# Projection groups of a decoder layer in another order: own keys first, key copies on ScalarE, squares one group later, conditioning chunks parted

### What is the reference?

```python
def decoder_layer(x, c, attend, p, lam, lam_init):
    mod = (jax.nn.silu(c) @ p['w_ada'] + p['b_ada'])[:, None, :]
    sh1, sc1, g1, sh2, sc2, g2 = jnp.split(mod, N_MOD, axis=-1)
    h = rmsnorm(x) * (1 + sc1) + sh1
    m, k, v, vs = mix_tokens(h, attend, p, lam, lam_init)
    x = x + g1 * m
    h = rmsnorm(x) * (1 + sc2) + sh2
    x = x + g2 * hier_moe(h, p)
    return x, k, v, vs
...
def mix_tokens(h, attend, p, lam, lam_init):
    z = h @ p['w_in']                 # 1024 -> 2560: q, k, v, u, vs, 512 columns each
...
    o = attend(q, k, v, lam)          # differential attention, 4 heads, causal, relative bias
    o = rmsnorm(o, p['g_subln']) * (1.0 - lam_init)
    vs = layernorm(vs.reshape(B, T, N_SG_GROUPS, SG_CH), p['g_sg_ln'], p['b_sg_ln'])
    sg = u.reshape(B, T, N_SG_GROUPS, SG_CH) * spatial_gate(vs, p['w_s'], p['b_s'])
    return merged @ p['w_o'], k, v, vs     # merged: o and sg side by side
```

### Which lines change?

Within a group, the two row matmuls of the own keys come first and the gate's rows (with layer norm) after them; the first two `norm_blk` stay with the gate's rows, the last two move to the value rows. The partner's keys are evicted by ScalarE instead of VectorE, and the own turned keys in one ScalarE operation instead of two. `norms` is called for the group before, one call behind each value tile and one behind each query half; those of group 7 stand after the loop. Of the two conditioning chunks of a group the first moves to the middle, and loads run two chunks ahead instead of one, with chunk 5 asked for before the first group. The weight copies of groups 1 to 3 are two instead of four, and in the attention there is one every 10 units instead of every 12.

```diff
-                if n >= 4 and n + 1 < 12:
-                    ada_load(n + 1)
+                if n >= 4 and n + 2 < 12:
+                    ada_load(n + 2)
...
             for n in range(4):
                 ada(n)
+            ada_load(5)
             xload(0)
...
                 for j in range(2):
                     bk = nextbank()
+                    rows_mm(bk, hT, 512, j)
+                    P.copy('dve', k16s[j], bk[:])
+                    stage_out(kp[t0 + j * 128:t0 + (j + 1) * 128, :], bk)
+                for j in range(2):
+                    bk = nextbank()
                     rows_mm(bk, hT, 2048, j)
                     ln_groups(bk[:], 128, vlbs[j])
                     norm_blk(g + 1, j)
-                for j in range(2):
-                    bk = nextbank()
-                    rows_mm(bk, hT, 512, j)
-                    P.copy('dve', k16s[j], bk[:])
-                    stage_out(kp[t0 + j * 128:t0 + (j + 1) * 128, :], bk)
-                    norm_blk(g + 1, 2 + j)
                 for hh in range(2):
                     bk = nextbank()
                     cols_mm(bk, hT, 512 + hh * 256, 256)
-                    P.copy('dve', KT[:, hh * 2:hh * 2 + 2, q0 + 256:q0 + 512], bk[:].rearrange("p (h t) -> p h t", h=2))
+                    P.act(KT[:, hh * 2:hh * 2 + 2, q0 + 256:q0 + 512], bk[:].rearrange("p (h t) -> p h t", h=2), AF.Copy)
...
-                    P.act(KT[:, :, q0 + j * 128:q0 + (j + 1) * 128], pKT[:, j * 512:(j + 1) * 512].rearrange("p (h t) -> p h t", h=4), AF.Copy)
-                prepass(2 if g else 0, KT[:, 3, q0:q0 + 256])
+                P.act(KT[:, :, q0:q0 + 256].rearrange("p h (j t) -> p h j t", j=2),
+                      pKT.rearrange("p (j h t) -> p h j t", j=2, h=4), AF.Copy)
+                if g:
+                    prepass(1 if g < 4 else 2, KT[:, 3, q0:q0 + 256])
                 for j in range(4):
                     bk = nextbank()
                     rows_mm(bk, hT, 1024, j)
-                    P.copy('dve', VS[:, g * 4 + j, :, 0:128], bk[:].rearrange("p (h c) -> p h c", h=4))
                     if j < 2:
                         stage_out(vp[t0 + j * 128:t0 + (j + 1) * 128, :], bk)
+                        norm_blk(g + 1, 2 + j)
+                    P.copy('dve', VS[:, g * 4 + j, :, 0:128], bk[:].rearrange("p (h c) -> p h c", h=4))
+                    if g:
+                        norms(KT, q0 - 512 + j * 128, (g - 1) * 16 + j * 4)
+                if g < 4:
+                    ada(4 + 2 * g)
                 for hh in range(2):
...
+                    if g:
+                        norms(QT, t0 - 256 + hh * 128, 128 + (g - 1) * 8 + hh * 4)
+                if g:
+                    prepass(1 if g < 4 else 2, QT[:, 3, t0:t0 + 256])
...
-                prepass(2 if g else 0, QT[:, 3, t0:t0 + 256])
...
-                for j in range(4):
-                    norms(KT, q0 + j * 128, g * 16 + j * 4)
-                for j in range(2):
-                    norms(QT, t0 + j * 128, 128 + g * 8 + j * 4)
                 if g < 4:
-                    ada(4 + 2 * g)
                     ada(5 + 2 * g)
 
+            for j in range(4):
+                norms(KT, 7 * 512 + j * 128, 7 * 16 + j * 4)
+            for j in range(2):
+                norms(QT, 14 * 128 + j * 128, 128 + 56 + j * 4)
...
-                if j % 12 == 11:
+                if j % 10 == 9:
                     prepass(1)
```

### What did one profiled run look like?

The page is one execution under the profiler, slowest core; times in us unless marked ns, Lnnn a source line. Parts: engine busy times, 40 slices in busy tenths (PEclk is TensorE's granted clock), DMA queues, the critical chain, the costliest instruction groups (busy, mean ns, idle before and its releaser), DMA issues.

```text
span 2099.1 us, 31571 instructions; the slowest of 8 cores (2053.6 to 2099.1 us)
## 1 busy us (share of the span) xinstructions
PE 1293.3 (62%) x10432; PEld 739.4 (35%) x10432; DVE 1000.9 (48%) x2139; ACT 720.1 (34%) x1017; POOL 387.8 (18%) x422
## 2 busy tenths in 40 slices
PE   2466555666757777767775776576426788888100
PEld 0233233333436446436533543233113334434000
DVE  1234333444446546646655777674442223222476
ACT  1222121222137547547643653142201122222232
POOL 1000000000012222223232333000011222222331
PEclk8677777878779888888886777698658999999655
DMA  9926677577649877787788766279637878654684
GB/s 164 178 69 108 122 120 118 100 121 111 97 149 238 226 229 226 225 248 221 213 244 222 219 193 193 76 167 194 137 112 260 287 276 277 224 171 167 220 291 169
DMA packets 85267, 387.41 MB, mean 185 GB/s; under 512 B 15858, under 2 KB 28863, under 8 KB 64244
## 3 DMA queue, kind: packets, MB, share of 16 engines
q0 software_dynamic: 51744, 290.76, 56.7%
q1 hardware_dynamic: 33364, 94.65, 13.8%
HBM read 494.89 MB, written 105.42 MB: 286 GB/s over the span
## 4 chain that ended last, share of the span: by engine, by line
PE 35%; DMA 24%; DVE 21%; issue 11%; ACT 7%; SPq 1%; DVEq 1%; POOL 0%; ACTq 0%; POOLq 0%
PE pb L131 30%; DMA s_A<-wbscr,s_A 7%; PE pb L135 5%; DMA s_A<-w_ada 4%; DVE s_W L174 3%; DVE s_W L163 3%; DVE s_A L163 3%; DMA s_A<-cache_k,s_xn 3%; DMA s_A<-cache_v,s_xn 3%; DMA x1scr<-s_W 3%; ACT s_A L146 2%; DMA s_W<-h2scr,s_A 2%; DVE s_A L169 2%; ACT s_W L146 2%; DVE s_W L160 1%
## 5 line engine op out<-in xcount | busy, mean ns | idle before, releaser
L131 PE MATMUL pb<-s_A,s_W 128*128 128x129 bf16 (+2 forms) x4024 | 681.3, 322 | 173.3 <-DMA s_A<-wbscr,s_A 50.8
L131 PEld LDWEIGHTS pb<-s_A,s_W 128*128 128x128 bf16 (+1 forms) x4024 | 335.6, 107 | 505.7 <-issue 337.0
L146 ACT ACTIVATE s_W<-pb,s_cst 128x1024 bf16<-128x1024 f32 (+1 forms) x288 | 303.3, 1066 | 209.2 <-PE pb L131 188.1
L146 ACT ACTIVATE s_A<-pb 128x512 f32<-128x512 f32 (+3 forms) x195 | 141.0, 731 | 308.7 <-PE pb L131 250.3
L146 ACT ACTIVATE s_W<-pb 128x512 bf16<-128x512 bf16 (+2 forms) x178 | 106.1, 597 | 385.6 <-PE pb L131 286.0
L135 PE MATMUL pb<-s_idb,s_W 128*128 128x128 bf16 x1668 | 143.0, 237 | 147.9 <-ACT s_A L146 70.3
L131 PE MATMUL pb<-s_W,s_A 128*128 128x256 bf16 (+2 forms) x1088 | 188.6, 311 | 38.5 <-DVE s_W L174 33.2
L174 DVE CAST s_W<-s_A 128x2048 bf16<-128x2048 f32 x128 | 156.5, 1224 | 87.3 <-PE pb L131 40.0
L131 PE MATMUL pb<-s_A 64*128 64x256 bf16 (+3 forms) x1314 | 168.4, 311 | 18.2 <-DVE s_A L160 18.0
L135 PEld LDWEIGHTS pb<-s_idb,s_W 128*128 128x128 bf16 x1668 | 116.5, 107 | 173.4 <-issue 160.4
L163 DVE TENSOR_TENSOR s_W<-s_W,pb 128x512 bf16<-128x512 f32 x48 | 33.0, 688 | 238.8 <-PE pb L135 228.5
(11 more groups left out here) (168 smaller groups left out, 1389.0 us busy)
## 6 DMA issues: line engine op xcount, KB each, us to landing
wbscr<-w_exp POOLq DMA_DIRECT2D x64, 768.0 KB
yscr<-s_W SPq DMA_DIRECT2D x48, 512.0 KB, 7.7
s_xt<-xp SPq DMA_DIRECT2D x32, 512.0 KB, 3.5
s_A<-w_ada POOLq DMA_DIRECT2D x12, 1024.0 KB
s_A<-xp SPq DMA_DIRECT2D x16, 512.0 KB, 5.4
x1scr<-s_W SPq DMA_DIRECT2D x16, 512.0 KB, 6.9
s_A<-x1scr SPq DMA_DIRECT2D x16, 512.0 KB, 6.5
yp<-s_A SPq DMA_DIRECT2D x16, 512.0 KB, 2.8
```

The source lines that it names most:

```text
L131: return self._add('pe', 'c', lambda e: e.matmul(out, lhsT, rhs, start=start, stop=stop, **kw), [lhsT, rhs], [out])
L146: return self._add('act', 'c', lambda e: e.activation(out, in_, func, bias=bias, scale=scale, **kw), rd, [out, accum_out])
```

### How long did it take before?

| what | us |
|---|---|
| median of three runs | 2104.15 (2099.95 to 2117.84) |
| the profiled execution | 2100.63 |
| its slowest core's span | 2099.1 |
| TensorE busy in the span | 1293.3 (62%) |
| VectorE, ScalarE, GpSimd busy | 1000.9, 720.1, 387.8 |

### What was expected?

The prediction took no engine to be full in the projection groups, with TensorE waiting for latencies. Gains of 22 and 68 us, less charges of 8, 4 and 15 us, gave 63 us: 2041 us, range 2012 to 2070.

### What happened to the run time?

Run time went down by 1.3%.

The changed kernel takes 2077.36 us (median of 10 runs, 2068.67 to 2108.79), the kernel before in the same comparison 2104.61 us. The ratio is 0.9866, with a 95% interval of 0.9834 to 0.9898: faster by about 27 us, where 63 us were forecast. The ratios in this document leave out runs in which the cores of one die show a lower granted clock and take longer; medians and ranges hold every run. The profiled execution took 2071.49 us, and its slowest core spans 2069.2 us.

The account below looks back on a forecast made before the run.

Parts of the forecast that it names:

- Keys first and merged eviction: Projection groups: TensorE's waits of 8.5 and 3.1 us for the turned keys would go, 11.6 us a group.
- The squares behind the value tiles: Projection groups: new TensorE waits behind value tiles, about 5 us for each of the first two, 1.4 otherwise; 13 us a group.
- the old squares: Projection groups of the kernel before: one tile passing back and forth made the squares cost 8.1 us a group.
- 22 us of gain for groups 4 to 7: Groups 4 to 7 would each go from about 50 to 44.5 us, 22 us in all.
- The 3 us for the gate product: Ahead of the old squares: some 3 us a group saved, its VectorE work now overlapping the next group's keys.
- Groups 0 to 3: Loading conditioning two ahead: groups 1 to 3 from 70 to about 54 us, group 0 to about 50; together 68 us.
- The charges: Costs set against the 90 us of gains: trailing squares 8 us, earlier chunk 5 load 4 us, attention weight copies 15 us.
- The squares after the loop: After the last group: the trailing squares would cost 8 us.
- Asking for chunk 5 before the first group: At the start, where DMA is full: the earlier load would cost 4 us.
- Five more weight copies in the attention: Attention: 24 copies held gathers back near 5 us each before; five more were charged 15 us.

### Why was the prediction wrong: the gain of the new order went into a new wait?

The forecast was 2041 us with a range of 2012 to 2070; 2077.4 us were measured. The direction was right and the size was not.

**Main cause of what was measured.** The change gained 27 us because the conditioning chunks, loaded two ahead instead of one and used further apart, no longer hold TensorE up. The chain before had three steps of 28.55, 26.70 and 26.94 us for `w_ada` in groups 1 to 3, in which TensorE stood still for 12.6, 10.9 and 2.2 us; after there is none. With only the conditioning part and the fewer, later weight copies put into the kernel before, the time was 2087.2 us against 2107.6 us, ratio 0.9904 (0.9869 to 0.9939), and the whole change has 0.9866 (0.9834 to 0.9898). So some three quarters of the gain come from there, a share that these intervals leave rough. Earlier loads, the chunk in the middle and the fewer copies were not tried apart. The trace speaks for the loads: from the issue of chunk 8's load to its first matmul the changed kernel has 51.7 us (189.01 to 240.70 us), more than the 28.55 us that the longest such load took before.

**Keys first and merged eviction: right.** The forecast said that TensorE's two waits for the turned keys, 8.5 and 3.1 us a group, would go and groups 4 to 7 fall to 44.5 us. The waits went. With the squares put back at the end of their group and the rest kept, groups 4 to 6 took 44.2 to 44.5 us. That this kernel's 2041.1 us is the forecast of the whole change is luck: group 0 took 67.9 us in it, where 50 were forecast.

**The squares behind the value tiles: the step that failed.** The forecast put TensorE's wait for the squares, spread behind the value tiles of the next group, at 13 us a group. It measured 18.7 us: 8.71 us at the first value tile and 4.28 at the second where 5 and 5 were set, 1.27 at each of the next two where 1.4 was set, and 1.50 and 1.67 at the query tiles, where nothing was set. So 19.7 us of waits (8.5, 3.1 and 8.1 for the old squares) were exchanged for 18.7 us, and groups 4 to 6 went from 51.2, 51.2 and 51.9 to 50.8, 50.9 and 52.3 us, where the forecast had 22 us of gain for groups 4 to 7. The forecast's own terms do not give its 5.5 us a group either: 11.6 + 8.1 + 3 - 13 is 9.7. The 3 us for the gate product were counted twice, for that product stands inside the 8.1 us (the longest single wait, 4.6 us, covers it); without them the terms give 6.7 us, and with the measured wait 1.0 us. The squares' place is worth 32 us of the whole kernel (2041.1 us with them back at the group's end at a ratio of 0.9714, against 0.9866). By the groups' lengths this gain lies in groups 4 to 7 and in the 7.9 us after the loop; in groups 1 to 3 it was at most 2.5 us each, and group 0 got 10 us longer. Without the squares of groups 0 to 6, and without their work, it took 2005.9 us.

**Why the first wait is 8.7 us.** In the trace VectorE works in program order, and the first square stands behind two layer norms, three row norms and the value copy. Calling the third and fourth row norm behind the squares cut the first two waits to 6.82 and 2.02 us and the kernel to 2053.8 us. These two row norms are thus a part of it, not most; the rest was not parted. At the two query tiles the trace names ScalarE as what the square waited for, 6.4 us in two waits. The program's tracking compares plain address ranges, and a strided slice over all heads covers this group's eviction too, so a square of the last group waits for a copy that it does not read. That these ranges cause the wait was read from the code and the trace, not tried.

**Groups 0 to 3: 68 us forecast, 44.8 us measured.** This is the second miss, 23 us, and about as large as that in groups 4 to 7. Groups 1 and 2 took 53.9 and 54.1 us, where 54 were forecast; that is luck in part, for the squares' wait was there too, 17.9 us instead of 13. Group 3 took 68.8 us: it computes chunks 10 and 11, TensorE works 44.33 us in it against 36.64 us in group 1, and it waits another 4.3 us for the chunks' sums. The forecast did not set it apart, though it was the longest group before, too (73.3 us). Group 0 took 57.9 us for 50: its first chunk now stands in the middle, where TensorE waited 14.2 us, ended by the 9.47 us load of the bias row `b_ada`, issued at 114.89 us behind the row loads. The chunk's weights were there, its small companion was not.

**The charges.** The squares after the loop cost 7.9 us of waits (8 forecast). Asking for chunk 5 before the first group was charged with 4 us, but the start was not held back: TensorE began the first group at 90.66 us against 91.49. Five more weight copies in the attention were charged with 15 us; it grew by 8.2 us in the mean of the cores, and by 6.9 us in the kernel that shares only the conditioning and copy part. The 15 us did not follow from their own basis, some 5 us a copy, which gives 24 us. Smaller charges hid some 10 us of the two misses.

**The clock.** In group 5 of the changed kernel, after the waits of 8.71 and 4.28 us, eight matmuls of 512 columns took 3.57 us; after one of 1.27 us they took 1.89 us. The granted clock was 0.50 in both slow tiles and 1.00 in the third, the levels of 1.2 and 2.4 GHz; ahead of the long wait, from 380 to 387 us, it had been 1.00. By the Trainium skill, "TensorE: Matmul & The Clock Gate", section "What's actually happening", "the default state is throttled, and activity releases the throttle"; the trace agrees, with 3.57 us behind a stop and 1.89 us once work had gone on. The length of the last stop does not settle it: with the two row norms behind the squares, a tile behind 2.02 us took 2.60 us, and the next, behind only 1.28 us, took 3.57 us at a granted clock of 0.50. The two slow tiles cost 2 x (3.57 - 1.89) = 3.4 us a group. It is no large extra loss against the other orders, for they pay it behind their own stops: with the squares at the group's end, the two 256-column tiles behind a stop of 3.93 us took 5.09 us together instead of the usual 3.66 us. Over the whole group 5 TensorE was busy for 31.5 us before, 32.1 us after and 32.4 us with the squares at the end.

### What carries over to other kernels?

A small matmul whose input comes from another engine should not stand ahead of a large one that needs nothing from there: TensorE took both in order, and six such stops cost 18.7 us a group, the same six in a row at the group's end 8.1 us. Before spreading a dependent chain over a loop, list what stands ahead of each link on every engine, and count each wait of the old order once. A transfer's step on the chain of waits is not what removing it gives back; the engine's own idle time there is the nearer measure. When a load is moved ahead, look at its small companions: here TensorE waited 14.2 us for a bias row that had not been moved with the weights. Moving it was not tried.

### What did the runs show of the hardware that was not expected?

With the squares of groups 0 to 6 gone, the chain of the slowest core went through the input rows: two loads of 512 KB took 32.93 and 34.71 us from issue to landing, where the median in the same stretch was 4.0 us, while the GpSimd queue, with twelve weight copies issued, took 63.1% of the DMA engines' time. In the groups of the kernel before, the slowest such load on its slowest core took 9.2 us, in those of the changed kernel 4.7 us. So a load that is quick in the median was eight times slower at times. That the bulk copies did it is likely from these shares, but no run took the copies away.
